# Prompt attention: the transposes of a job one quarter of a step later, the compressed branch's transposes behind the first score tile

**Profile.** The page is one execution under the profiler, slowest core; times in us unless marked ns, Lnnn a source line. Parts: engine busy times, 40 slices in busy tenths (PEclk is TensorE's granted clock), DMA queues, the critical chain, the costliest instruction groups (busy, mean ns, idle before and its releaser), DMA issues. The chain is left out here.

```text
span 2523.5 us, 38214 instructions
## 1 busy us (share of the span) xinstructions
PE 2323.6 (92%) x15224; PEld 1749.8 (69%) x15224; DVE 1073.6 (43%) x1974; ACT 569.6 (23%) x1319; POOL 1062.1 (42%) x927
## 2 busy tenths in 40 slices
PE   7997999789999999999987999999998989999998
PEld 5775544466777777666766778687785767777776
DVE  3113775435331341467886445363543144312422
ACT  1002665311000000144553323232420010000001
POOL 4231444246653464455643131121215446544643
PEclk9998899899999999999998999999998999999998
DMA  9723000731212211311124020110202222112210
GB/s 333 214 81 115 1 1 4 246 128 62 84 50 78 90 67 67 131 51 67 67 70 39 6 101 6 55 48 22 85 6 104 75 76 84 67 67 84 84 67 38
DMA packets 53019, 196.99 MB, mean 78 GB/s; under 512 B 15666, under 2 KB 26674, under 8 KB 36722
## 3 DMA queue, kind: packets, MB, share of 16 engines
q1 hardware_dynamic: 45794, 173.65, 20.6%
q0 software_dynamic: 3856, 15.61, 1.8%
q10 hardware_dynamic: 3200, 5.35, 1.1%
HBM read 170.66 MB, written 32.17 MB: 80 GB/s over the span
## 5 line engine op out<-in xcount | busy, mean ns | idle before, releaser
L1698 PE MATMUL ps<-hid,ring 128*128 128x288 f32 x768 | 194.8, 410 | 23.1 <-DVE hid L1805 23.1
L1698 PE MATMUL ps<-xn,ring 128*128 128x288 f32 x768 | 201.4, 411 | 9.4 <-DVE xn L1789 9.1
L1698 PEld LDWEIGHTS ps<-hid,ring 128*128 128x128 f32 x768 | 146.6, 192 | 64.6 <-DVE hid L1805 24.9
L1698 PEld LDWEIGHTS ps<-xn,ring 128*128 128x128 f32 x768 | 146.5, 192 | 53.4 <-issue 8.0
L218 PE MATMUL ps<-xn,ring 128*128 128x288 f32 x640 | 157.5, 410 | 13.5 <-DVE xn L414 13.5
L1726 ACT ACTIVATE p<-ps 128x288 f32<-128x288 f32 x48 | 19.7, 410 | 627.2 <-PE ps L1698 627.2
L1771 POOL TENSOR_TENSOR prod<-prod,rstd 128x1152 f32<-128x1152 f32 x32 | 83.8, 2620 | 180.7 <-DVE prod L1851 163.3
L218 PEld LDWEIGHTS ps<-xn,ring 128*128 128x128 f32 x640 | 123.0, 192 | 47.5 <-DMA ring<-in_w_nsa_in 13.5
L2937 PE MATMUL ps<-xn,ring 128*128 128x288 f32 x512 | 138.3, 416 | 3.6 <-PE ps L3002 3.6
L1698 PE MATMUL ps<-x_sum,wsum 128*128 128x288 f32 x512 | 135.0, 418 | 3.2 <-DVE x_sum L1792 2.5
L802 POOL TENSOR_SCALAR ring<-ring,fac 128x128 f32<-128x128 f32 (+2 forms) x96 | 92.2, 976 | 108.2 <-DVE fac L1034 108.2
(11 more groups left out here) (465 smaller groups left out, 4816.5 us busy)
## 6 DMA issues: line engine op xcount, KB each, us to landing
ring<-in_w_mlp SPq DMA_DIRECT2D x64, 1024.0 KB, 5.0
ring<-in_w_gdn_in SPq DMA_DIRECT2D x16, 1024.0 KB, 5.0
ring<-in_w_nsa_in SPq DMA_DIRECT2D x10, 1024.0 KB, 14.3
ring<-in_w_gdn_z SPq DMA_DIRECT2D x8, 1024.0 KB, 4.9
x<-in_seq_state SPq DMA_DIRECT2D x4, 2048.0 KB, 8.2
out_seq_state<-x SPq DMA_DIRECT2D x4, 2048.0 KB, 11.0
ring<-in_w_gdn_out SPq DMA_DIRECT2D x8, 1024.0 KB, 5.8
out_win_old<-in_win_rows POOLq DMA_DIRECT2D x1, 8064.0 KB, 49.7
```

Source lines behind the costliest of these rows:

```text
L1698: mm = nc.tensor.matmul(S.ps[:, base + BANK[p], 0:HT], stationary(p, blk.units[pair // 4], pair % 4), moving(blk.kind, p, pair), start=pai ...
```

**Timings so far.**

| what | value |
| --- | --- |
| median of 3 runs | 2523.38 us (2521.55 to 2529.52) |
| the profiled execution | 2525.3 us, span 2523.5 us |
| share of the span that is busy: TensorE, VectorE, ScalarE, GpSimd | 92%, 43%, 23%, 42% |
| prompt attention, from the trace | about 234 to 437 us |
| its `qk` matmuls (L829), first and last start | 234.5 and 419.0 us |

**Reference program.**

```python
def masked_softmax(logits, mask):
    logits = jnp.where(mask, logits, NEG_INF)
    m = jnp.max(logits, axis=-1, keepdims=True)
    e = jnp.where(mask, jnp.exp(logits - m), 0.0)
    s = jnp.sum(e, axis=-1, keepdims=True)
    return e / jnp.where(s > 0, s, 1.0)
...
    lc = jnp.einsum('ntghd,ncgd->ntghc', qg, kc) + bc
    pc = masked_softmax(lc, (dc >= 0)[:, None, None, :])
    oc = jnp.einsum('ntghc,ncgd->ntghd', pc, vc)
...
    osel = jnp.einsum('ntghjs,ntgjsd->ntghd', ps.reshape(n, tq, g, hpg, kk, sb), vsel)
...
    ow = jnp.einsum('ntghk,nkgd->ntghd', pw, vw)
    o = gt[..., 0:1] * oc + gt[..., 1:2] * osel + gt[..., 2:3] * ow
```

**Patch.** The three transpose groups of job `step - 2` move from quarters 0, 1, 2 to quarters 1, 2, 3, on TensorE and ScalarE alike. The compressed branch's transposes and their copies move from the end of each odd step to its quarter 0. The tile that takes those copies, `cprobt`, gets two buffers, so that a copy waits for the product of two before and not of one before. The counting of the PSUM banks (`chunk_no`) follows the new order.

```diff
-        cprobt = sb("cprobt", [NC, 2, TP])
+        cprobt = sb("cprobt", [NC, 2, 2, TP])
...
         for step in range(NJ + 3):
-            for s in range(PT):
-                if s < 3 and 0 <= step - 2 < NJ:
-                    for half in range(2):
-                        chunk_no[step - 2, half, s] = at
-                        at += 1
             if step % 2 == 1 and step < NJ:
                 for half in range(2):
                     chunk_no["cmp", step // 2, half] = at
                     at += 1
+            for g in range(PT - 1):
+                if 0 <= step - 2 < NJ:
+                    for half in range(2):
+                        chunk_no[step - 2, half, g] = at
+                        at += 1
...
-                                          S.vc[:, NSEQ, (m // 4) * 128 + 64 * half:][:, 0:64], cprobt[:, half, :],
+                                          S.vc[:, NSEQ, (m // 4) * 128 + 64 * half:][:, 0:64], cprobt[:, m % 2, half, :],
...
                 for s in range(PT):
                     if step < NJ:
                         qk(step, s)
-                    if s < 3 and 0 <= step - 2 < NJ:
-                        turn(step - 2, s)
+                    if s == 0 and step % 2 == 1 and step < NJ:
+                        cmp_turn(step // 2)
+                    if s > 0 and 0 <= step - 2 < NJ:
+                        turn(step - 2, s - 1)
                     if 0 <= step - 3:
                         times_v(step - 3, s)
-                if step % 2 == 1 and step < NJ:
-                    cmp_turn(step // 2)
...
-                    if m >= 1:
-                        act.wait_ge(cpv, m)
-                    nc.scalar.activation(cprobt[:, half, :], S.ps[0:NC, TB + n % 2, :], ACT.Copy).then_inc(turned_out, 1)
+                    if m >= 2:
+                        act.wait_ge(cpv, m - 1)
+                    nc.scalar.activation(cprobt[:, m % 2, half, :], S.ps[0:NC, TB + n % 2, :], ACT.Copy).then_inc(turned_out, 1)
...
                     if s == 1 and step < NJ and step % 2 == 0:
                         cmp_exp(step // 2)
-                    if s < 3 and 0 <= step - 2 < NJ:
-                        turned_copy(step - 2, s)
-                if step % 2 == 1 and step < NJ:
-                    cmp_turned(step // 2)
+                    if s == 0 and step % 2 == 1 and step < NJ:
+                        cmp_turned(step // 2)
+                    if s > 0 and 0 <= step - 2 < NJ:
+                        turned_copy(step - 2, s - 1)
```

**Forecast.** TensorE's list was taken to bound the stage loosely, busy 38.13 of 40 us at clock 0.91. A gain of 8 us, bounded by idle at some 7.5, against a cost of 8 to 9 gave about +1.5 us: 2525 us, range 2513 to 2536.

**Effect.** The kernel now needs 0.70% more time.

The changed kernel takes 2545.17 us (median of 9 runs, 2534.61 to 2549.09) against 2524.4 us before in the same comparison: a ratio of 1.0070, 95% interval 1.0051 to 1.0088. That is 0.70% slower, and outside the range that was given. The means lie 17.7 us apart, which is the ratio's 0.70%, the medians 20.8 us.

A forecast was written before the change was run, and what follows sets the result against it.

The forecast's parts named there:

- slack against GpSimd is worth nothing: TensorE's 8.2 us of waits before transposes, put down to GpSimd, are really for banks behind ScalarE's copy; slack wins nothing.
- the compressed transposes would wait for the third group's copy behind the widest exp: Start of odd steps: wait for 0.68 us exp, 0.43 us half copy, partly hidden; costs 8 to 9 us.
- the even step would win about 1 us by losing its first transposes: Quarter 0 of even steps loses 1.09 us of transposes; VectorE gets its second score tile sooner, 8 us in 8 pairs.
- The way to the slower side named in the prediction: Odd-step stall not hidden at all delays next tile's chain, about 1.5 us in 8 pairs, nothing won, 2535 us.

**Why the prediction was wrong.**

The main cause: at the start of each odd step TensorE waits 1.9 us for ScalarE's copy of the third transpose group, because that copy now stands behind the widest exp, and the clock falls to half behind the wait. With that one copy moved ahead of the exp, and nothing else, the kernel takes 2523.31 us instead of 2545.17.

- That slack against GpSimd is worth nothing: right. On TensorE's matmuls the waits ahead of the full branches' transposes that were put down to GpSimd's scaling fell from 8.2 us to none (260 to 420 us), but those put down to ScalarE's copy rose from 1.8 us to 10.6 us: the wait stayed, and only its name changed. The kernel with that one copy moved ahead has the same slack and is no faster than the kernel before (ratio 0.9991). The row of before (L851 is the full branches' transposes, L930 the copies):

```profile
PE ps L851 <- ACT probt L930: 1.8, 8, 0.4
```

- That the compressed transposes would wait for the third group's copy behind the widest exp: the right mechanism, and the right place. Its size is the step that failed. The wait was put at 0.68 us of exp and 0.43 us of half a copy, partly hidden, about 1 us in a pair of steps. Measured: 1.9 us of wait. TensorE arrives 0.07 us after ScalarE's first exp of that tile has begun (349.17 against 349.10 us), so both halves of the tile's exp (0.69 and 0.68 us) count and not one, and nothing is hidden.
- The clock was left out of that price. Behind the wait the product with V takes 1.98 instead of 1.08 us and the next scores 1.22 instead of 0.70, together 1.4 us. An odd step takes 14.57 us in the changed kernel (348.68 to 363.25) and 11.16 us with the copy moved ahead: 3.4 us, of which wait and clock explain 1.9 and 1.4. At seven such crossings (the first pair of steps has no third group yet) that is 24 us, beside a difference of 21.9 us between the medians. Added up in the two traces, these seven odd steps take 103.2 and 78.1 us, while the six even steps from step 4 on take 78.4 us in both: the loss lies in the odd steps.
- That the even step would win about 1 us by losing its first transposes: wrong. It took 11.96 us before (326.24 to 338.20) and 12.35 us after (336.33 to 348.68). The clock falls in its first quarter in both, here in the windows of before and then of after:

```profile
328.00:331.70 3.70, 3.70 (x15) 1.90 (x14) 3.30 (x13) 1.47 (x6) 0.89 (x2) 0.54 0.00 0
```

```profile
338.10:342.30 4.20, 4.20 (x17) 1.81 (x16) 3.80 (x15) 0.81 (x4) 1.41 (x2) 0.59 0.00 0
```

After the change VectorE takes up the even step's second tile only 0.6 us sooner (5.55 us after the step's start against 6.16), since it is still busy when the scores come, and the second group of transposes now waits 0.86 us for a copy that stands behind the second tile's exp and the compressed exp; before, then after:

```profile
332.40 0.77 DVE L973 TENSOR_TENSOR ps<-ps,toep 128x256 f32<-128x256 f32 x2 [0.53 <-PE ps L829]
```

```profile
341.88 0.74 DVE L973 TENSOR_TENSOR ps<-ps,toep 128x256 f32<-128x256 f32 x2
...
344.93 1.00 PE L851 MATMUL ps<-cst,ring 128*128 128x128 f32 x6 [0.86 <-ACT probt L930]
```

In two of the six even steps from step 4 on the clock doesn't fall in the first quarter. TensorE then gets ahead, waits 2.44 us at the same place (row below), and the clock falls behind it, to 0.52 over 317.70 to 321.20 us; such a step takes 13.9 us. No run moved this copy. What was won lies in the odd steps, 11.95 us before against 11.16 with the third group's copy ahead. From step 4 on that kernel won 5.1 us in the odd steps and lost 7.3 in the even ones; its first four steps won 3.4.

```profile
316.71 1.00 PE L851 MATMUL ps<-cst,ring 128*128 128x128 f32 x6 [2.44 <-ACT probt L930]
```

- The way to the slower side named in the prediction, the stall not hidden at all, was the one that happened. It was priced at 1.5 us in each pair of steps and 2535 us; the fall of the clock that comes with the wait makes up most of the rest.

What stays open: what brings the clock down in the even steps' first quarter, where TensorE doesn't idle first. In the kernel with the compressed transposes moved alone the clock fell in the odd step and stayed at 1.00 in the first quarter of the even step after it (361.31 to 366.10 us). What the two buffers of the compressed part's tile bring by themselves was not measured.

**What to carry to other kernels.**

When transposes share two PSUM banks, every group waits for the copies of the group before it, so ask where those copies stand in the copying engine's own list: a copy behind a long exp, which itself waits for a maximum, keeps the bank for the sum of all three. If the copy's data are ready earlier, put it ahead; here this cost ScalarE nothing, since it idled 1.76 us at that point. Price a wait of TensorE of two us or so with the clock that may fall behind it: here 1.4 us on top of 1.9.

**What the runs showed of the hardware.**

A single wait of 1.9 us in an otherwise dense stretch was followed by about half the clock (0.52 over 3.1 us), a wait of 2.4 us by 0.52 over 3.5 us and one of 2.9 us by 0.53 over 6.2 us. Behind a wait of 2.2 us the clock stayed at 1.00 for two more us of work and was 0.50 only in the compressed scores and what follows them. Behind a wait of 0.9 us it stayed at 1.00 for the whole odd step that was looked at (366.18 to 378.17 us). A wait is not the only thing that a fall follows: in the kernel before the clock was 0.54 over 328.0 to 331.7 us with TensorE busy throughout and no wait ahead of it.
